# First products that take the high parts first, and attention maps mixed one unit later

### What does this kernel compute?

```
def rms_norm(x, g):
    xf = x.astype(F32)
    y = xf * lax.rsqrt(jnp.mean(xf * xf, axis=-1, keepdims=True) + EPS)
    return (y * g.astype(F32)).astype(x.dtype)
...
        p = jax.nn.softmax(s, axis=-1)
        a = (p[:, :, 0] - lam * p[:, :, 1]).astype(v.dtype)
        return jnp.einsum('bhqk,bkhe->bqhe', a, v)
...
    o = rms_norm(o, subln_g) * (1.0 - lam_init)
...
            h = rms_norm(x, a_norm_mix[j])
            x = x + diff_attention_mixer(h, mem, a_w_in[j], a_lam_q1[j], a_lam_k1[j], a_lam_q2[j], a_lam_k2[j],
                                         a_subln[j], a_mem_norm[j], a_w_mem_kv[j], a_w_out[j], lam_init)
...
            x = x + dense_swiglu(rms_norm(x, dense_norm[j]), dense_w_gate_up[j], dense_w_down[j])
...
        a = rms_norm_2(h, pre_mix_g[i])
        z = a @ w_in[i]
```

### Which lines change?

A new function makes the first half of a stage's first product in three passes: the eight high by high products, which wait for one pair of high parts at a time, then the eight with the low weights, then the eight with the low columns, pair by pair. The waits for all low parts ahead of the stages go. In the recurrent stage the turned columns use the banks in another order, and in the second block's input stage the first product goes to another bank, and the wait for the scaled copy comes after it. The nine fillers behind the transposes now run only where no parts are made. Where a norm is marked early, which the first one now is, the first weight piece's parts are made ahead of the columns' parts. In the first mixer VectorE mixes the maps of unit s - 1 after the maxima of unit s and ahead of the weight split, the next scores wait for the maxima alone where the unit had two maps, and the roots of the heads' norms are made by VectorE in small steps instead of by ScalarE. The function for these steps is moved and given a width.

```diff
                     roped, spaced)
-    def banks_free():
+    def banks_free(*but):
         for s in psum_readers:
-            if s.base > s.known:
+            if s.base > s.known and s not in but:
                 pe.wait_ge(s.sem, s.base)
                 s.known = s.base
...
         vec.reciprocal(ssq, ssq).then_inc(inverted.sem, inverted.one())
+    def inverse_root_vector(x, width):
+        bits, y, z = STI[:, 8:8 + width].bitcast(I32), STI[:, 12:12 + width], stat(width)
+        chained(vec.tensor_scalar(bits, x.bitcast(I32), 1, None, ALU.arith_shift_right))
+        chained(vec.tensor_scalar(y.bitcast(I32), bits, -1, 0x5f3759df, ALU.mult, ALU.add))
+        y = y.bitcast(F32)
+        for k in range(3):
+            chained(vec.scalar_tensor_tensor(z, y, -0.5, y, ALU.mult, ALU.mult))
+            chained(vec.tensor_tensor(z, z, x, ALU.mult))
+            chained(vec.scalar_tensor_tensor(y if k < 2 else x, z, 1.5, y, ALU.add, ALU.mult))
     DIAG = GC[:, 0, :].rearrange("p (t n) -> p t n", t=TT)
...
     def norm_columns(gain, first, loaded=(), parts=True, full=False, rows=False, meanwhile=None, busy=None, scratch=None,
-                     issue=None, tail=0, early=False):
+                     issue=None, tail=0, early=False, turned_at=(4, 5, 6, 7)):
...
         def turned_bank(i):
-            return bank(4 + i).rearrange("p (k t) -> p k t", k=2)
+            return bank(turned_at[i]).rearrange("p (k t) -> p k t", k=2)
         def tensor():
...
                                          start=True, stop=True)
                 last.then_inc(turned.sem, turned.one())
-            if busy and busy[2] is AH:
+            if not parts:
                 keep_busy(0, 9, AH)
...
             if issue is not None:
                 issue()
+            if early:
+                W.scalar_high(first)
             for i in range(4):
                 act.wait_ge(turned.sem, turned.at(i + 1))
...
         W.sync_loads(first + RAWS)
+    def parts_ready(which, i):
+        if i % 2 == 0:
+            pe.wait_ge(which.sem, which.base - 3 + i // 2)
+    def fresh_product(to, wh, wl, cut, form, value):
+        pe.wait_ge(W.high_made.sem, value)
+        parts_ready(hid_low, 0)
+        for i in range(KT):
+            parts_ready(hid_high, i)
+            ops = (HH[:, i, cut], wh[:, i, :]) if form == "rows" else (wh[:, i, cut], HH[:, i, :])
+            pe.matmul(to, *ops, start=i == 0, stop=False)
+        pe.wait_ge(W.low_made.sem, value)
+        for i in range(KT):
+            ops = (HH[:, i, cut], wl[:, i, :]) if form == "rows" else (wl[:, i, cut], HH[:, i, :])
+            pe.matmul(to, *ops, start=False, stop=False)
+        for i in range(KT):
+            parts_ready(hid_low, i)
+            ops = (HL[:, i, cut], wh[:, i, :]) if form == "rows" else (wh[:, i, cut], HL[:, i, :])
+            last = pe.matmul(to, *ops, start=False, stop=i == KT - 1)
+        return last
     def project_tensor(c, n, form, bank_of=4, spread_over=4, halves=(0, 1)):
         wh, wl, value = W.parts(c)
         wh, wl = (x.rearrange("p (k n) -> p k n", k=KT) for x in (wh, wl))
-        if halves[0] == 0:
+        if n and halves[0] == 0:
             pe.wait_ge(W.low_made.sem, value)
         to = bank(bank_of + n % spread_over)
         for s in halves:
             cut = slice(s * P, (s + 1) * P)
+            if n == 0 and s == 0:
+                last = fresh_product(to[:, 0:256], wh, wl, cut, form, value)
+                continue
             for i in range(KT):
                 if form == "rows":
...
         def tensor():
             banks_free()
-            earlier(pe, hid_low, hid_high)
             for n, form in enumerate(forms):
                 if n >= 4:
...
     def differential_mixer():
-        norm_columns(GAINS[:, 0, :], a_in[0], (const_in,),
+        norm_columns(GAINS[:, 0, :], a_in[0], (const_in,), early=True,
                      scratch=ARENA[:, 4 * S:4 * S + 2 * D].rearrange("p (a b) -> p a b", a=TT))
         used[0] = 0
...
             pe.wait_ge(evac.sem, evac.at({2: (2, 2, 6, 6, 9, 9)[h], 1: 4}[maps]))
             if s:
-                pe.wait_ge(exped.sem, exped.at(groups[s]))
+                read = maxed if UNITS[s - 1][0] == 2 else exped
+                pe.wait_ge(read.sem, read.at(groups[s]))
             for m in range(maps):
                 for q, w, c in segments(s):
...
         def tensor():
             banks_free()
-            earlier(pe, hid_low, hid_high, step, finish_v, evac)
             piece_tensor(0, 0, 1)
             memory_turn_tensor(0)
...
             act.copy(pt[s % 2][:, 0:n], bank(2)[:, 0:n]).then_inc(p_copied_a.sem, p_copied_a.one())
-        def root_scalar(i):
-            act.wait_ge(averaged.sem, averaged.at(i + 1))
-            act.activation(ssqs[i], ssqs[i], ACT.Sqrt).then_inc(rooted.sem, rooted.one())
         def turned_pair(j):
             return bank(TURNED[j]).rearrange("p (k t) -> p k t", k=2)
...
                 if s in HALVES and HALVES[s][-1] == 1:
                     piece_scalar(HALVES[s][0])
-                if s in (5, 9):
-                    root_scalar((5, 9).index(s))
                 if s == 6:
                     high_scalar(0)
                 if s == 9:
                     high_scalar(1)
-            root_scalar(2)
+            act.activation(idle, idle, ACT.Sqrt).then_inc(step_a.sem, step_a.one())
             high_scalar(2)
             high_scalar(3)
...
                                                     ssqs[i][:, 2 * t + k:2 * t + k + 1])
             chained(last)
-            vec.tensor_scalar(ssqs[i], ssqs[i], 1.0 / P, EPS, ALU.mult, ALU.add).then_inc(averaged.sem, averaged.one())
+            chained(vec.tensor_scalar(ssqs[i], ssqs[i], 1.0 / P, EPS, ALU.mult, ALU.add))
         def scale_rows_vector(i):
-            vec.wait_ge(rooted.sem, rooted.at(i + 1))
-            chained(vec.reciprocal(ssqs[i], ssqs[i]))
+            inverse_root_vector(ssqs[i], 4)
             for t in range(TT):
                 part = O[:, t, 2 * i * P:(2 * i + 2) * P].rearrange("p (h e) -> p h e", h=2)
...
                 if 1 <= s < N:
                     weights_vector(s)
+                if 1 <= s <= N:
+                    combine_vector(s - 1)
                 if s in AHEAD:
                     W.vector_low(splits[AHEAD[s]])
-                if s < N:
-                    combine_vector(s)
                 if s == 4:
                     squares_vector(0, 2)
...
             wh, wl, value = W.parts(piece(j))
             wh, wl = (x.rearrange("p (k n) -> p k n", k=KT) for x in (wh, wl))
-            pe.wait_ge(W.low_made.sem, value)
+            if j:
+                pe.wait_ge(W.low_made.sem, value)
             if j >= 4:
                 pe.wait_ge(gated.sem, gated.at(j - 3))
             for h in range(2):
+                if j == 0 and h == 0:
+                    last = fresh_product(bank(4)[:, 0:256], wh, wl, slice(0, P), "columns", value)
+                    continue
                 for i in range(KT):
                     last = product(pe, bank(4 + j % 4)[:, h * 256:(h + 1) * 256], wh[:, i, h * P:(h + 1) * P],
...
         def tensor():
             banks_free()
-            earlier(pe, hid_low, hid_high)
             for p in range(pairs):
                 gate_up_tensor(2 * p)
...
     def recurrent_mixer():
-        norm_columns(GAINS[:, 2, :], b_in, busy=(4, 18, AH), tail=2)
+        norm_columns(GAINS[:, 2, :], b_in, busy=(4, 18, AH), tail=2, turned_at=(6, 7, 4, 5))
         used[0] = 0
         qT, kT, F_, B_ = room(HEADS, S), room(HEADS, S), room(HEADS, S), room(HEADS, S)
...
         def tensor():
             banks_free()
-            earlier(pe, hid_low, hid_high, step)
             for n in range(13):
                 if 4 <= n < 8:
...
         def in_tensor():
-            banks_free()
-            earlier(pe, hid_low, hid_high, columns_in)
+            banks_free(gained)
             for n in range(5):
+                if n == 1:
+                    earlier(pe, gained, columns_in)
                 if n >= 4:
                     pe.wait_ge(evac.sem, evac.at(n - 3))
-                project_tensor(first + n, n, "rows")
+                project_tensor(first + n, n, "rows", bank_of=4 if n else 3)
             for t in range(TT):
                 pe.wait_ge(roped.sem, roped.at(t + 1))
...
                 turn_rows(ZQK, t, 4, 2 * t + 1, 2)
             pe.wait_ge(evac.sem, evac.at(4))
-            earlier(pe, gained)
             for t in range(TT):
                 for i in range(KT):
...
                 W.scalar_high(min(first + n + 2, first + 6))
                 act.wait_ge(W.used.sem, W.used_at[first + n])
-                copies[n](seen(n)).then_inc(evac.sem, evac.one())
+                copies[n](seen(n) if n else bank(3).rearrange("p (s n) -> p s n", s=2)).then_inc(evac.sem, evac.one())
             act.wait_ge(evac.sem, evac.at(5))
             for t in range(TT):
```

(4 more changed lines are left out.)

### What does the profiler show before the change?

The page is one execution under the profiler, slowest core; times in us unless marked ns, Lnnn a source line. Parts: engine busy times, 40 slices in busy tenths (PEclk is TensorE's granted clock), DMA queues, the critical chain, the costliest instruction groups (busy, mean ns, idle before and its releaser), DMA issues.

```text
span 2440.9 us, 33155 instructions
## 1 busy us (share of the span) xinstructions
PE 2312.1 (95%) x13436; PEld 2015.0 (83%) x13437; DVE 1781.1 (73%) x2261; ACT 1321.5 (54%) x1445; POOL 0.2 (0%) x5
## 2 busy tenths in 40 slices
PE   5979999988999999999999999989899999989998
PEld 5868999987888888888888888777799989769997
DVE  2255555774889898989898989864588874568885
ACT  3353334543776777777777777744443344444333
POOL 0000000000000000000000000000000000000000
PEclk9989999998999999999999999999899999989999
DMA  4422554322999999999998999942145544224541
GB/s 184 149 104 104 188 178 155 135 87 94 363 365 346 351 355 359 361 345 360 349 361 347 362 341 357 365 171 103 68 153 188 190 163 147 104 87 152 190 183 77
DMA packets 78816, 551.80 MB, mean 226 GB/s; under 512 B 9834, under 2 KB 10632, under 8 KB 12484
## 3 DMA queue, kind: packets, MB, share of 16 engines
q1 hardware_dynamic: 76062, 541.32, 59.2%
q10 hardware_dynamic: 2598, 8.30, 1.0%
HBM read 548.54 MB, written 1.05 MB: 225 GB/s over the span
## 4 chain that ended last, share of the span: by engine, by line
PE 81%; DVE 8%; ACT 5%; DMA 4%; issue 2%; ACTq 0%; DVEq 0%
PE banks L147 23%; PE banks L149 22%; PE banks L148 22%; DVE weights_low L131 3%; DMA weight_ring<-in_moe_ff 3%; ACT weights_high L121 3%; PE banks L1633 1%; PE banks L627 1%; PE banks L403 1%; PE banks L375 1%; PE banks L2165 1%; PE banks L2196 1%; PE banks L1723 1%; PE banks L1215 1%; DVE hidden_columns_low L447 1%
## 5 line engine op out<-in xcount | busy, mean ns | idle before, releaser
L131 DVE TENSOR_TENSOR weights_low<-weight_ring,weights_high 128x2048 fp32r<-128x2048 f32 x500 | 1142.9, 2290 | 304.6 <-ACT weights_high L121 295.0
L121 ACT CAST weights_high<-weight_ring 128x2048 fp32r<-128x2048 f32 x500 | 953.5, 1908 | 145.6 <-PE banks L149 121.7
L147 PE MATMUL banks<-weights_high,hidden_columns_high 128*128 128x512 f32 (+1 forms) x1560 | 569.2, 365 | 21.1 <-DVE hidden_columns_low L2608 5.9
L149 PE MATMUL banks<-weights_high,hidden_columns_low 128*128 128x512 f32 (+1 forms) x1560 | 555.0, 356 | 0.0
L148 PE MATMUL banks<-weights_low,hidden_columns_high 128*128 128x512 f32 (+1 forms) x1560 | 554.0, 355 | 0.0
L147 PE MATMUL banks<-hidden_columns_high,weights_high 128*128 128x256 f32 x1280 | 365.9, 286 | 10.5 <-DVE statistics L564 8.6
L149 PE MATMUL banks<-hidden_columns_high,weights_low 128*128 128x256 f32 x1280 | 364.7, 285 | 0.0
L148 PE MATMUL banks<-hidden_columns_low,weights_high 128*128 128x256 f32 x1280 | 364.7, 285 | 0.0
L147 PEld LDWEIGHTS banks<-weights_high,hidden_columns_high 128*128 128x128 f32 x1560 | 300.6, 193 | 63.3 <-issue 15.2
L149 PEld LDWEIGHTS banks<-weights_high,hidden_columns_low 128*128 128x128 f32 x1560 | 299.8, 192 | 40.7
L148 PEld LDWEIGHTS banks<-weights_low,hidden_columns_high 128*128 128x128 f32 x1560 | 300.7, 193 | 35.7
(11 more groups left out here) (390 smaller groups left out, 1936.1 us busy)
## 6 DMA issues: line engine op xcount, KB each, us to landing
weight_ring<-in_moe_ff SPq DMA_DIRECT2D x336, 1024.0 KB, 5.6
weight_ring<-in_conv_ff SPq DMA_DIRECT2D x66, 1024.0 KB, 4.8
weight_ring<-in_dense_ff SPq DMA_DIRECT2D x33, 1024.0 KB, 4.8
weight_ring<-in_w_in SPq DMA_DIRECT2D x18, 1024.0 KB, 4.8
weight_ring<-in_b_w_in SPq DMA_DIRECT2D x13, 1024.0 KB, 4.8
weight_ring<-in_a_w_in SPq DMA_DIRECT2D x10, 1024.0 KB, 6.7
weight_ring<-in_cmp_w SPq DMA_DIRECT2D x8, 1024.0 KB, 4.8
weight_ring<-in_w_o SPq DMA_DIRECT2D x8, 1024.0 KB, 4.9
```

The lines of the kernel that those rows point to most:

```text
L121: act.copy(self.high[:, s % PARTS, :], self.raw[:, c % RAWS, :]).then_inc(self.high_made.sem, self.high_made.one())
L131: vec.tensor_tensor(self.low[:, s % PARTS, :], self.raw[:, c % RAWS, :], f32(self.high[:, s % PARTS, :]), ALU.subtract).then_inc(self.low_ ...
L147: pe.matmul(to, lh, rh, start=first, stop=False)
L149: return pe.matmul(to, ll, rh, start=False, stop=last)
```

### What were the times without the change?

| what | value |
|---|---|
| time, median of 3 (lowest, highest) | 2439.27 us (2436.83, 2443.55) |
| profiled execution: time, span | 2442.18 us, 2440.9 us |
| PE busy, share of the span | 2312.1 us, 95% |
| DVE, ACT busy | 1781.1 us, 1321.5 us |
| chain that ended last: PE, DVE, ACT, DMA | 81%, 8%, 5%, 4% |
| PE busy in 0 to 31.7 us | 6.50 us |
| PE busy in 93 to 120, to 150, to 180, to 206 us | 22.41, 25.70, 19.70, 22.20 us |
| PE granted clock in the same four | 0.87, 0.98, 0.84, 0.88 |

### What was predicted before the run?

TensorE's split products were taken to bound the kernel; 2.2 + 2.7 + 1.7 + 6.5 + 8 = 21 us less at starts, 0 from the first mixer, perhaps 3 us taken back by half clock: 2421 us, range 2409 to 2433.

### Faster or slower?

The edit hardly moved the run time (-0.49%).

The changed kernel takes 2429.80 us (2428.66 to 2431.14, six runs) where the kernel before, in six runs, takes 2443.31 us (2436.83 to 2444.18): a ratio of 0.9951 with a 95% interval of 0.9940 to 0.9963, 13.5 us less. The profiled executions have spans of 2429.5 and 2440.9 us. Their difference of 11.4 us is the net of two parts that go opposite ways.

| from norm to norm | before, us | after, us | difference |
|---|---|---|---|
| first mixer | 193.45 | 205.54 | +12.1 |
| dense stage | 198.02 | 194.88 | -3.1 |
| recurrent mixer | 161.60 | 161.01 | -0.6 |
| experts | 1039.22 | 1036.28 | -2.9 |
| second block, layer 0: attention, convolution, embedding | 179.93, 200.06, 34.95 | 176.56, 198.43, 33.30 | -3.4, -1.6, -1.7 |

What follows compares the result with a forecast made beforehand.

Steps and rivals of the forecast that it cites:

- the sign: Whole kernel: faster, chance 0.81; within 0.3% 0.14; slower 0.05.
- Stage starts: First products of eight stages: high by high products fit behind the transposes; 18.9 us less.
- The recurrent stage: Start of the recurrent stage: the first half's last eight products end by 415.0 instead of near 416.7, 1.7 us less.
- The input stages: Second block's input stages: first product no longer waits for the scaled copy of the columns; 3 to 3.5 us less each.
- Half clock around the new gaps: Around the new gaps: stretches of half clock may take back 3 us of the 21.
- The very first product: Kernel's first product: the 8.6 us wait for the memory's squares stays, one weight split moves ahead of it; 2.2 us less.
- The first mixer's attention: First mixer: six turned maps wait about 2.1 us each, 13 in all, against 12.2 before; 0, give or take 5 us.
- A root by eleven small vector steps: First mixer, before a turned pair: costs about what the root and its table loads did; the 6.3 us wait stays.

### Why was the prediction right on the sign and wrong on the first mixer?

The forecast was 2421 us within 2409 to 2433, faster; measured were 2429.80 us. The main cause of the outcome: the first products that start with the high parts, pair by pair, take about 23 us away by the lengths of the stages, and the mixing of the attention maps behind the next unit's maxima, with the roots on VectorE, adds about 14 us. With the first mixer's attention put back alone (mixing order, roots, and scores that wait for the exponentials) the kernel took 2415.99 us, 13.8 us less than the changed one and 25.4 less than the 2441.41 of the kernel before beside it.

1. *Stage starts, forecast at 18.9 us in eight stages: right in size.* They gave 20.5 us. Convolution and embedding stages gave 1.6 to 1.7 us each (forecast 2), the dense stage 3.1 (2.7). That the overlap does it is shown by a kernel whose first product waits for all low parts before its first pass: it took 2449.48 us, 19.7 more than the changed one.

2. *The recurrent stage, forecast at 1.7 us: over-sized.* The first half of its first product ends 1.4 us sooner after the norm, but the stage up to the next norm is only 0.6 us shorter. The lead lasts until the last gaps of the stage: after a wait of 5.1 us for VectorE, TensorE resumes 121.7 us behind the norm's diagonal (538.15), before at 123.4 (530.80), 1.6 us sooner. The 14 products that multiply the heads (L1273, before L1237) then took 2.86 us in place of 2.07, in a stretch of 10 us with a granted clock of 0.66 (536.43 to 546.43) where it was 0.83 (527.45 to 537.45). So 0.8 us of the lead goes to half clock there.

3. *The input stages, forecast at 3 to 3.5 us each: right for layer 0 and under-sized for layer 1.* In layer 0 the next piece's low split, made behind the scaled copy, holds TensorE as forecast. The chain of the kernel after shows it:

```profile
1623.20 2.21 DVE weights_low L131
1625.41 0.14 issue
1625.55 0.36 PE banks L147
```

The stage gave 3.4 us, and 1.6 to 3.1 in the three runs with the new starts and other attention in the first mixer. Layer 1 gave 6.8. The old wait for the copy there was followed by half clock. The chain of the kernel before at that place:

```profile
2029.71 2.40 DVE hidden_columns L452 x4
...
2032.77 0.17 PE banks L147
2032.93 0.21 PE banks L148
2033.15 0.21 PE banks L149
2033.36 0.21 PE banks L147
```

and of the kernel after:

```profile
2027.65 0.50 PE banks L488 x2
2028.15 0.95 PE banks L492 x8
2029.10 0.96 PE banks L496 x8
2030.06 0.12 PE banks L147
```

Before, some 16 products came every 0.21 us, until about 2036.2, and they come every 0.12 us now: about 1.5 us. The product that opens the second half (L147 at 2030.06) comes 8.05 us after the norm's diagonal, before 13.56 (2036.77), so 5.5 of the 6.8 us are won by there, most of them by not waiting for the copy. Where the other 1.3 us are won is not shown.

4. *Half clock around the new gaps, forecast to take back 3 us of what the starts give: wrong in sign at the dense stage's start and layer 1's.* The gaps became shorter, and the clock rose with them: in 10 us around the dense stage's first products it was granted at 0.83 before and at 1.00 after.

5. *The very first product, forecast at 2.2 us: right in kind.* The wait for the memory's squares stayed (8.6 us before, 6.2 after), and the attention of the first mixer began 2.1 us earlier.

6. *The first mixer's attention, forecast at 0, give or take 5 us: the step that failed.* It took 116.4 us before and 130.6 after. The prediction saw the mechanism, six turned maps that each wait for the next unit's maxima and the mixing, but priced each at 2.1 us, by those two alone (four passes of 0.34 us and 0.76 make 2.1 already, which leaves nothing for the two small steps that it names). They cost 3.6 us each (21.4 in six). What it left out is the rest of VectorE's queue ahead of them: in one slot of the changed kernel, the mixing of a map whose exponentials were ready at 144.25 us came at 153.66, behind a weight split of 2.29 us, eleven root steps (149.55 to 151.69), a scaling of rows and the maxima. It also left out that the delay feeds on itself: in the same slot the late turn delays ScalarE's copy, then the high split, then the low split. With the old mixing order put back alone, the waits are 12.7 us in four and the kernel took 2421.21 us, 8.6 less (11.3 by the mixer's length). The order is thus the larger part of the loss.

7. *A root by eleven small vector steps, forecast to cost about what the root and its table loads on ScalarE did: too low by a few microseconds.* The steps stand in line ahead of the maxima: 2.14 us for eleven, about 0.2 us each. The roots put back on ScalarE alone gave 2427.38 us, 2.4 less (5.2 by the mixer's length); put back together with the scores' old wait, on top of the old mixing order, 5.2 less (2421.21 to 2415.99; 2.2 by the mixer's length). How that splits between the roots and the scores' wait is not shown. In the slot below, the table loads that the steps replaced lay on ScalarE, where it waited afterwards anyway. The timeline of the kernel before:

```profile
145.06 1.28 ACT L807 ACT_TABLE_LOAD   x1
146.35 0.21 ACT L807 ACTIVATE statistics<-statistics 128x4 f32<-128x4 f32 x1
146.57 1.28 ACT L794 ACT_TABLE_LOAD   x1
150.20 0.47 ACT L794 ACTIVATE arena<-banks,statistics 128x256 f32<-128x256 f32 x1 [2.35 <-DVE statistics L893]
```

Both loads were over at 147.85, and the exponentials then still waited 2.35 us for VectorE's maxima. The Trainium skill, "ScalarE: Activation LUTs", section "What ACT_TABLE_LOAD costs", gives about 1283 ns for the load, with which the 1.28 us agree, and 1380 ns more for a drain, 2.66 us in all. In these rows the root starts 0.01 us after the first load and the second load 0.01 us after the root, which leaves no room for a drain: two loads and the root take 2.79 us together (145.06 to 147.85), and the measurement decides.

8. *Half clock in the mixer* was in no term of its own, as the 3 us were taken off the 21 of the starts: of the 14.2 us that the attention takes longer, 5.2 are the busy time of the same 580 products, at a granted clock of 0.84 instead of 0.90. TensorE does nothing else in such a wait, as the projection stands behind the turn in its own queue. The Trainium skill, "TensorE: Matmul & The Clock Gate", section "The mechanism", says that matmuls start and end in program order; the trace agrees, as no product runs in the 2.86 us ahead of a turn at 144.09 us that waits for its mixing, while the weights of the projection behind it were split by 140.42.

The total came within the range by luck, since errors offset each other: 18 us less were forecast, and in the traces 11.4 us less are made of 20.5 from the eight starts and 2.1 from the very first product, 14.2 lost in the mixer and 2.9 in the experts' stage, which the change does not touch.

### What carries over to other kernels?

When a stage's first product waits for operands that two engines make in turn, order its passes by when the operands come: here 24 reordered products at each of eight stage starts gave about 20 us in all, and at two of them (the dense stage and layer 1's input) a shorter gap also gave back a stretch of half clock. Before work is moved behind another engine's next step, price the whole in-order queue ahead of it, not only the step it is put behind, and follow whether the consumer's delay comes back to the producer. A small operation moved from an engine that waits anyway to the one in front of the critical wait costs time there: three roots in eleven steps each, 2.14 us a root, cost 2.4 us by the medians and 5.2 by the mixer's length.

### What did the runs show that was not expected?

The experts' stage, whose code is the same in all of them, took 1039.2 us before, 1036.3 in the changed kernel, 1036.1 with the old mixing order, 1034.8 with the roots on ScalarE, 1035.0 with the whole first mixer put back and 1042.7 where the first products wait for all low parts. Thus a part of the difference between single executions, up to 6.4 us against the changed kernel, arises there. Between before and after, about half of the 2.9 us is clock at the stage's start: 20 to 30 us after its norm TensorE was granted 0.67 of full speed before and 0.98 after, and 32 products of 128 columns took 6.55 us before and 5.21 after. What changed the clock there is not shown. So the length of a part within an execution says more of it than the medians, though stages that no edit touched differ too, by up to 1.8 us in the input stage of layer 0 (176.56 to 178.34): by the first mixer's length the old mixing order is worth 11.3 us, by the medians 8.6.

In the mixer's late slots the projections from the first norm's columns are over and the gaps longest: in the window from 170 to 190 us of the kernel after TensorE was granted 0.61 of full speed, and its products with 512 columns came every 0.43 us (from 173.0), where they come every 0.23 us at full clock (from 207.5).

```profile
170.00:190.00 20.00, 10.13 (x36) 8.15 (x36) 9.45 (x39) 5.64 (x15) 0.00 (x0) 0.61 0.24 73
```
